# Attention on one core: the row maxima of two heads by one VectorE instruction over four PSUM banks

### What is the reference?

```python
qg = q.reshape(B, nb, Q_BLOCK, N_KV_HEADS, GQA_GROUP, HEAD_DIM).transpose(1, 0, 2, 3, 4, 5)
def one_block(qb):                       # 128 queries
    s = jnp.einsum("bqkgd,bskd->bkgqs", qb, k).astype(jnp.float32)
    p = jax.nn.softmax(s, axis=-1).astype(v.dtype)
    return jnp.einsum("bkgqs,bskd->bqkgd", p, v)
o = lax.map(one_block, qg)
```

### What was edited?

One reduction over the four banks writes both heads' maxima into two neighbouring columns, and one instruction turns both signs. The reduction waits for the scores of the second head and the exponential of the second head of step n-2; both exponentials wait for the one sign instruction.

```diff
     def probability(n):
         for z in range(2):
             c = 48 + (2 * n + z) % 4
-            act.wait_ge(*at("minus_peak", n, z))
+            act.wait_ge(*at("minus_peak", n))
...
     def peak(n):
-        for z in range(2):
-            c = 48 + (2 * n + z) % 4
-            peak = m.small[:, c:c + 1]
-            dve.wait_ge(*at("scores_mm", n, z))
-            if n >= 2:
-                dve.wait_ge(*at("probability", n - 2, z))
-            dve.e.tensor_reduce(peak, m.bank(2 * z, T), AX.X, ALU.max).then_inc(*dve.done("peak", n, z))
-            dve.wait_ge(*dve.turn)
-            dve.e.tensor_scalar(peak, peak, -1.0, None, ALU.mult).then_inc(*dve.done("minus_peak", n, z))
+        c = 48 + 2 * n % 4
+        peaks = m.small[:, c:c + 2]
+        dve.wait_ge(*at("scores_mm", n, 1))
+        if n >= 2:
+            dve.wait_ge(*at("probability", n - 2, 1))
+        dve.e.tensor_reduce(peaks, m.bank(0, 2 * T).rearrange("p (z k) -> p z k", z=2), AX.X, ALU.max
+                            ).then_inc(*dve.done("peak", n))
+        dve.wait_ge(*dve.turn)
+        dve.e.tensor_scalar(peaks, peaks, -1.0, None, ALU.mult).then_inc(*dve.done("minus_peak", n))
```

### What did one profiled run look like?

The page is one execution under the profiler, slowest core; times in us unless marked ns, Lnnn a source line. Parts: engine busy times, 40 slices in busy tenths (PEclk is TensorE's granted clock), DMA queues, the critical chain, the costliest instruction groups (busy, mean ns, idle before and its releaser), DMA issues. The chain is left out here.

```text
span 4040.3 us, 38227 instructions
## 1 busy us (share of the span) xinstructions
PE 3582.8 (89%) x16036; PEld 2690.2 (67%) x16036; DVE 2129.4 (53%) x2204; ACT 1565.0 (39%) x1553; POOL 502.5 (12%) x278
## 2 busy tenths in 40 slices
PE   6999889999993699999999999488598999999997
PEld 2466664368841577777777777366477787787786
DVE  1055552231224788888888888455886243232332
ACT  2011102231101567767677677326675232121221
POOL 0020110000000122222222222002300010010010
PEclk8999999999997899999999999799899999999999
DMA  5100004112041699999999999300101111111111
GB/s 200 47 22 11 16 6 140 42 37 89 27 151 63 239 342 369 347 349 359 353 353 364 346 360 327 121 16 11 42 1 42 32 47 53 42 47 47 47 47 63
DMA packets 316172, 567.46 MB, mean 140 GB/s; under 512 B 14829, under 2 KB 115169, under 8 KB 316001
## 3 DMA queue, kind: packets, MB, share of 16 engines
q1 hardware_dynamic: 311392, 548.24, 38.0%
q0 software_dynamic: 4608, 16.78, 1.7%
HBM read 539.81 MB, written 25.17 MB: 140 GB/s over the span
## 5 line engine op out<-in xcount | busy, mean ns | idle before, releaser
L1515 DVE TENSOR_TENSOR expert_w_low<-arena,expert_w_high 128x2048 fp32r<-128x2048 f32 x336 | 842.6, 2527 | 198.0 <-ACT expert_w_high L1508 197.4
L1508 ACT ACTIVATE expert_w_high<-arena 128x2048 fp32r<-128x2048 f32 x384 | 734.4, 1917 | 387.3 <-PE psum L401 320.9
L401 PE MATMUL psum<-expert_w_high,xsT_high 128*128 128x512 f32 x1024 | 406.7, 397 | 45.9 <-POOL expert_w_low L1515 40.7
L401 PE MATMUL psum<-expert_w_high,xsT_low 128*128 128x512 f32 x1024 | 400.3, 391 | 0.0
L401 PE MATMUL psum<-expert_w_low,xsT_high 128*128 128x512 f32 x1024 | 400.2, 391 | 0.0
L2565 DVE TENSOR_TENSOR ffn_w_low<-arena,ffn_w_high 128x1024 fp32r<-128x1024 f32 x72 | 88.3, 1226 | 531.7 <-ACT ffn_w_high L2559 531.7
L414 PE MATMUL psum<-ident,arena 128*128 128x128 f32 (+2 forms) x1330 | 189.0, 281 | 148.0 <-DVE arena L1449 63.6
L1515 POOL TENSOR_TENSOR expert_w_low<-arena,expert_w_high 128x2048 fp32r<-128x2048 f32 x48 | 223.8, 4663 | 739.7 <-ACT expert_w_high L1508 739.7
L401 PE MATMUL psum<-h3T_high,ffn_w_high 128*128 128x512 f32 x768 | 301.1, 392 | 13.6 <-DVE arena L2664 7.3
L401 PE MATMUL psum<-h3T_high,ffn_w_low 128*128 128x512 f32 x768 | 300.7, 392 | 0.0
L401 PE MATMUL psum<-h3T_low,ffn_w_high 128*128 128x512 f32 x768 | 300.4, 391 | 0.0
(11 more groups left out here) (328 smaller groups left out, 6256.8 us busy)
## 6 DMA issues: line engine op xcount, KB each, us to landing
arena<-in_expert_w_gate SPq DMA_DIRECT2D x128, 1024.0 KB, 7.6
arena<-in_expert_w_up SPq DMA_DIRECT2D x128, 1024.0 KB, 7.9
arena<-in_expert_w_down SPq DMA_DIRECT2D x128, 1024.0 KB, 8.5
arena<-in_ada_w SPq DMA_DIRECT2D x12, 2048.0 KB, 10.4
arena<-in_w_up SPq DMA_DIRECT2D x48, 512.0 KB, 3.7
arena<-in_w_in SPq DMA_DIRECT2D x44, 512.0 KB, 3.8
arena<-in_w_down SPq DMA_DIRECT2D x24, 512.0 KB, 3.7
arena<-in_x SPq DMA_DIRECT2D x4, 1024.0 KB, 16.0
```

The source lines that it names most:

```text
L401: mm = pe.e.matmul(out, x, y, start=(first and n == 0 and k == 0), stop=(last and n == len(pairs) - 1 and k == 2))
L1508: act.e.activation(m.expert_w[n % 3].high, m.staged[n % 8], ACT.Copy).then_inc(*act.done("expert_high", n))
L1515: lane.e.tensor_tensor(m.expert_w[n % 3].low, m.staged[n % 8], m.expert_w[n % 3].high.bitcast(F32), ALU.subtract).then_inc(*lane.done(f"ex ...
```

### How long did it take before?

| what | before |
|---|---|
| time, median of 3 runs | 4043.77 us (4039.49 to 4045.77) |
| the profiled execution | 4041.66 us, span 4040.3 us |
| PE busy, share of the span | 89% |
| DVE busy | 53% |
| ACT busy | 39% |
| 2900 to 2950 us (attention): PE, DVE, ACT busy | 46.42, 41.73, 35.48 of 50 us |

### Faster or slower?

Run time stayed within half a per cent, up by 0.30%.

The changed kernel takes 4054.69 us (median of 9 runs, 4050.81 to 4059.74) against 4042.71 us before (median of 9 runs, 4037.81 to 4045.93). The ratio is 1.0030, with a 95% interval of 1.0021 to 1.0039: it is slower, by about 12 us. The profiled execution took 4056.9 us, with a span of 4055.6 us.

A forecast was written before the change was run, and what follows sets the result against it. It took a loop over VectorE and ScalarE, no engine full, as the bound: 2.5 + 4.39 = 6.89 us a step, 0.67 more per pair, about 11 us over sixteen pairs, giving 4054.5 us, between 4044 and 4061.

The forecast's parts named there:

- No engine is full, and a loop over VectorE and ScalarE sets the order: Attention stage, steps of about 6.5 us: maxima, exponentials, copies of turned probabilities and their low parts precede the next maxima.
- A joint maximum takes 2.29 us and VectorE gains 0.25 us a step: VectorE in each attention step: joining saves one fixed cost of a maximum and one of a sign, about 0.25 us.
- The first exponential can't begin before 2.5 us, the rest of the loop takes 4.39 us, so a step takes 6.89 us and two take 0.67 us more than before: Attention loop: the first head's exponential waits for both maxima, about 2.5 us; with 4.39 us after it, two steps take 13.78.
- Sixteen pairs make 11 us: All 32 attention steps: 0.67 us more per two steps, over sixteen pairs, adds about 11 us.
- The strongest way to the other side: Attention steps: later exponential hides behind ScalarE and TensorE waits, 0.25 us saved in each of 32; about 4036 us; no own chance.

### Why the time came out as predicted, and where the 12 us lie

**The main cause.** The changed kernel takes 4054.69 us instead of 4042.71 mainly because the first head's exponential has to wait for both heads' maxima. In a step without a fold it began 1.44 us after the start of the maximum and now begins after 2.52 us; in a step with a fold ScalarE was busy until 2.45 us anyway. From the first exponential the rest of the loop takes 4.30 us (two exponentials, the copy of the second head's turned probabilities, two low parts), and only then does VectorE take the next maxima. So all steps now last 6.82 us, where those without a fold lasted 6.27 and those with one 6.755. A release 1.08 us later makes the step without a fold only 0.55 us longer, because the rest of the loop took 4.83 us there before: ScalarE waited between the two exponentials for the second sign, and VectorE waited for the scores ahead of the next maximum. That the wait does it, and not the wide instruction, was shown by changing the wait alone: with the old instructions and the first exponential waiting for the second head's sign, the release came at 2.77 us, each step took 7.07 us and the kernel 4065.57 us, slower than the changed one at 4054.69. With one sign for two separate maxima the release came at 2.58 us, a step took 6.88 us and the kernel 4058.57 us. Three releases, 2.52, 2.58 and 2.77 us, and each time 4.30 us more: the step follows the release one to one.

That the forecast of 4054.5 us lies within 0.2 us of the median is luck: the runs of one kernel spread over 8 to 9 us, and the terms of the sum were not those of the trace, as shown below. The direction, and the later release as its cause, were not luck. The prediction's points, one by one:

- *No engine is full, and a loop over VectorE and ScalarE sets the order.* Right for the changed kernel, where the chain of waits holds no TensorE. For the kernel before it lacked TensorE, which held 29% of that chain and was busy for 46.42 of 50 us: a step without a fold ran from the low parts over TensorE's turns and scores to the next maximum, and a step with one over the folds and turns to ScalarE's copies.
- *A joint maximum takes 2.29 us and VectorE gains 0.25 us a step.* Right: 2282 ns, and from the first maximum's start to the last sign's end 2.49 us instead of 2.74. The gain was not lost in the instruction; it became waiting, as the low parts waited 46.4 us instead of 27.5 for ScalarE in the same window.
- *The first exponential can't begin before 2.5 us, the rest of the loop takes 4.39 us, so a step takes 6.89 us and two take 0.67 us more than before.* Right in kind, a little long: 2.52 + 4.30 = 6.82, two steps 0.615 us more. The 4.39 us came from a row of the chain, which starts a maximum where the low part ahead of it ends (2972.37); by the timeline that maximum starts at 2972.29, and the rest of the loop was 4.31 us. Mixing the two views made the two steps before 0.08 us too long and the two after 0.16.
- *Sixteen pairs make 11 us.* The measured 12.0 us is near that, but the sum is made otherwise. In the profiled executions the stretch from the first step to the last grew by 13.07 us. The 27 steady intervals make 8.54 of it. The first interval, in which ScalarE had nothing else to do, makes 1.12 (the release 1.09 us later), the fourth 0.54, and the second and third 2.87. If those two had come to 6.82 us like the others, they would have grown by 0.85; the other 2.0 us, an estimate, are a term that the prediction lacked: TensorE's clock. VectorE waited 1.30 and 0.95 us for the scores ahead of the maxima that end them (2883.50 and 2891.09 us), where it had waited 0 and 0.26 us before, and no steady step of the changed kernel has such a wait.
- *The strongest way to the other side: the later exponential hides and 0.25 us a step come out whole, 4036 us.* It hid only in the steps with a fold. With the joint form in those steps alone the kernel took 4045.8 us (ratio 0.9995 to 1.0014) and their intervals went from 6.755 to 6.83 us; with it in the others alone 4049.22 us (1.0006 to 1.0026), and theirs went from 6.27 to 6.82.

The part of the clock is seen in two stretches, the kernel before first and then the changed one (length, busy us and count of PE, PEld, DVE, ACT and POOL, granted clock, DMA share, GB/s):

```profile
2878.00:2882.00 4.00, 3.35 (x25) 2.57 (x26) 2.69 (x5) 2.74 (x6) 4.00 (x2) 1.00 0.14 54
...
2886.00:2890.00 4.00, 4.00 (x35) 3.31 (x33) 3.41 (x5) 2.43 (x5) 0.00 (x0) 1.00 0.00 0
```

```profile
2878.00:2882.00 4.00, 2.71 (x16) 2.14 (x18) 2.34 (x5) 3.27 (x6) 4.00 (x3) 0.78 0.00 0
...
2886.00:2890.00 4.00, 3.23 (x16) 2.48 (x18) 2.34 (x4) 3.28 (x6) 0.00 (x0) 0.63 0.00 0
```

A clock of 1.00 is 2.4 GHz and 0.50 is 1.2 GHz. In stretches of half a microsecond the kernel before has 1.00 from 2877.5 us on. The changed kernel has 1.00 as early, from 2877.0 us, but falls back twice, to 0.50 from 2880.5 to 2883.5 us and from 2887.5 to 2890.0 us. Ahead of the first fall TensorE had stood idle for 1.58 us, done turns for 1.25 us and stood idle again for 0.58 us; before, it was 1.50, 1.25 and 0.22 us, without a fall. The kernels that change only the wait, or only the sign, also fall back to 0.50 twice in these steps.

Whether the later release causes the falls is not shown, since the clock can differ without the change. The kernel with the joint form only from the fifth step on, in the steps without a fold, runs the first four steps by the instructions of before. Its TensorE records agree with those of before to 0.01 us until the turns at 2878.43 us, which took 1.25 us before and 1.97 us there:

```profile
2878.00:2882.00 4.00, 3.57 (x16) 2.95 (x18) 2.36 (x4) 2.85 (x6) 4.00 (x2) 0.50 0.15 58
```

The granted clock was 2.4 GHz in the one and 1.2 GHz in the other, after the same work of TensorE: no matmul for 29 us until 2872.11 us, then one step's scores and eight turns. That kernel's second and third intervals are 8.25 and 7.66 us instead of 6.52 and 6.27, 3.1 us lost without the change's touching them. The kernel with the joint form in the steps with a fold starts with the same instructions too, and its clock rose as before: its first four intervals are those of before, to 0.01 us. So the clock fell back in all three kernels whose first steps are changed, and two of the three whose first steps are not kept it up. How much of the 12 us it makes in the runs without a profile stays open; they don't show it. The Trainium skill's page "TensorE: Matmul & The Clock Gate", section "Part 1: The HAM clock gate", says that the moment of the rise varies between runs of one kernel; the two traces, of kernels with the same instructions up to there, agree.

Of the 15.3 us between the two profiled spans, 3.0 lie behind the last step's maximum, in stages that the change doesn't touch; why is not known.

### What carries over to other kernels?

Joining two instructions saves one fixed cost, here about 0.25 us a step, but gives both results at the later time; look for the consumer of the first result, and read from the timeline when it was ready. Where it was ready earlier (1.44 us here) the join can lengthen the loop, here by 0.55 us for a release 1.08 us later, and where it was busy until then (2.45 us) the join costs next to nothing. The Trainium skill's page "Perfetto Trace Analysis", section "Optimizing Scalar/DVE Operations", ties grouping to a saturated engine and, where the engine is not saturated but makes others wait, says that breaking instructions up may get work done sooner; the trace agrees, as VectorE was busy 41.73 of 50 us, and the kernel with the join was 12 us slower.

### What did the runs show of the hardware?

- A VectorE maximum over 2048 columns of four PSUM banks takes 2282 ns, over 1024 columns of two 1222 ns. By these two lengths a column costs about 1.04 ns and an instruction some 160 ns more (an estimate). Whatever the reach over four banks adds is less than the second instruction that it saves.
- With the same instructions up to that point, TensorE's granted clock in 2878 to 2882 us was 1.00 in one kernel and 0.50 in another, and the two steps after it took 3.1 us longer in the second.
- TensorE's granted clock can also fall back within a stage: in the changed kernel it fell from 1.00 to 0.50 twice between 2880 and 2888 us, while TensorE did scores and turns with pauses of 0.58 to 2.05 us between them.
